# First two periods of an encoder-layer kernel reordered: two weight pieces held for two tiles, transfers placed ahead of powers on GpSimd, later loads of the x rows

## The edit

The order of the opening and of period 1 is rewritten; the arithmetic is the same.

- The v piece and the first channel piece go into buffers 0 and 1 of ring B, which are idle then, are cast once, and serve tiles 0 and 1 (`second_head`); they are written back after tile 1's v. The other pieces of these two periods still go through ring A.
- Loads of ring A are issued at named places (`ahead(0, n)`), not at each use; `ahead_before` puts two of them ahead of the powers of tile 0's third and fourth norm.
- The x rows of tile 0 move from SyncE's queue to GpSimd's, behind the channel piece 1; those of tile 1 and the sample inputs come within period 1. The memory tokens load later, into a part of `xbuf` in place of a ring buffer.
- The stores of memory keys and values and of the folded query weights wait until the piece `mo0` has landed (`behind`), save the first pair.
- The v of tile 1 is computed between the products and transposes of tile 0's second norm; FFN units follow after two channel pieces, then 3 for each piece.

```diff
@@
 SMP = ("q0", "q1", "sk", "sv", "mo0", "mo1")
-CASTS = {"in_v": 2, "out0": 2, "out1": 2}
-CASTS.update({"in_c%d" % m: 2 for m in range(4)})
+CASTS = {"out0": 2, "out1": 2}
+CASTS.update({"in_c%d" % m: 2 for m in range(1, 4)})
 CASTS.update({"gu%d" % j: 2 for j in range(11)})
@@
     ST = sample_tile(NT)
-    sa = ["in_v"]
-    sb = []
+    sa = []
+    sb = ["in_v", "in_c0"]
     for t in range(NT):
-        sa += ["in_c%d" % m for m in range(4)] + ["out0", "out1"]
+        sa += ["in_c%d" % m for m in range(1 if t < 2 else 0, 4)] + ["out0", "out1"]
         if t == 0:
-            sa += ["mk0", "mk1", "qT0", "qT1", "mv0", "mv1", "mo0", "mo1", "in_v"]
+            sa += ["mk0", "mk1", "qT0", "qT1", "mv0", "mv1", "mo0", "mo1"]
             sb += ["gu%d" % j for j in range(11)] + (DN if NT > 1 else [])
@@
-    def use(self, name, q=0, ahead=None):
+    def use(self, name, q=0, ahead=None, keep=False):
         i = self.used[q]
         assert self.seqs[q][i] == name, (i, self.seqs[q][i], name)
         self.used[q] += 1
-        if (q, i) in self.back:
-            s = i % RING[q]
-            e = self.mark("back%s%d" % ("AB"[q], s), q, i, by=16)
-            self.at["back", name] = e
-            self.stored[q, i] = e
-            self.put("back", q, i, name)
+        if (q, i) in self.back and not keep:
+            self.write_back(q, i)
         self.ahead(q, i + (RING[q] - 2 + q if ahead is None else ahead))
         return q, i
+
+    def write_back(self, q, i):
+        name = self.back[q, i]
+        e = self.mark("back%s%d" % ("AB"[q], i % RING[q]), q, i, by=16)
+        self.at["back", name] = e
+        self.stored[q, i] = e
+        self.put("back", q, i, name)
+
+    def ahead_before(self, unit, q, upto):
+
+        n = len(self.order)
+        self.ahead(q, upto)
+        new = self.order[n:]
+        del self.order[n:]
+        k = self.order.index(unit)
+        self.order[k:k] = new
@@
     def mem(self, pn, n):
-        self.piece["mem", pn, n] = self.use("%s%d" % (pn, n))
+        self.piece["mem", pn, n] = self.use("%s%d" % (pn, n), 0, 0)
         for q in range(2):
             self.take(("mem", pn, n, q))
             e = self.mark("mem", pn, n, q)
             i = self.lend("scr", ("mem", pn, n, q), "kv_out", pn, n, q)
             self.mark("kv_copy", pn, n, q)
             self.give(("mem", pn, n, q), self.mark("kT", pn, n, q))
-            self.at["kv_out", pn, n, q] = self.mark("kv_out%d" % i, pn, n, q, by=16)
+            self.kv_slot[pn, n, q] = i
         self.end(self.piece["mem", pn, n], e)
         self.put("mem", pn, n)
+    def kv_store(self, pn, n):
+        for q in range(2):
+            self.at["kv_out", pn, n, q] = self.mark("kv_out%d" % self.kv_slot[pn, n, q], pn, n, q, by=16)
+        self.put("kv_store", pn, n)
+
     def fold_q(self, n):
-        self.piece["fq", n] = self.use("qT%d" % n)
+        self.piece["fq", n] = self.use("qT%d" % n, 0, 0)
         for dm in range(8):
             self.take(("fq", n, dm))
             e = self.mark("fq", n, dm)
             self.give(("fq", n, dm), self.mark("qk_copy", n, dm))
         self.end(self.piece["fq", n], e)
+        self.put("fq", n)
+
+    def fold_q_store(self, n):
         self.at["fold_out", "qk%d" % n] = self.mark("fold_out%d" % n, by=16)
-        self.put("fq", n)
+        self.put("fold_q_store", n)
     def fold_o(self, n):
-        self.piece["fo", n] = self.use("mo%d" % n)
+        self.piece["fo", n] = self.use("mo%d" % n, 0, 0)
         for i in range(8):
@@
         self.put("setup")
         self.load_xT(0)
-        self.ahead(0, 2)
-        self.put("load_mem")
+        self.ahead(1, 1)
+        self.ahead(0, 3)
         self.take("bias0")
         self.take("bias1")
         self.marks("bias bss bsb")
         self.give("bias0", self.at["bsb",])
         self.give("bias1", self.at["bss",])
         self.put("bias")
-        pc = use("in_v")
+        self.pc_v = use("in_v", 1, 0, keep=True)
         for j in range(4):
-            self.v(0, j, pc)
+            self.v(0, j, self.pc_v)
             self.vs(0, j)
             if j:
                 self.vn(0, j - 1)
         self.vn(0, 3)
-        for m in range(4):
-            self.c(0, m, use("in_c%d" % m), False)
-            if m == 0:
-                self.load_ln(0)
-                for j in range(4):
-                    self.load_x(0, j)
-        pc = [use("out0"), use("out1")]
+        self.pc_c0 = use("in_c0", 1, 0, keep=True)
+        self.c(0, 0, self.pc_c0, False)
+        self.load_ln(0)
+        self.c(0, 1, use("in_c1", 0, 0), False)
+        self.ahead(0, 4)
+        self.load_x0()
+        self.c(0, 2, use("in_c2", 0, 0), False)
+        self.ahead(0, 5)
+        self.put("load_mem")
+        self.c(0, 3, use("in_c3", 0, 0), False)
+        self.ahead(0, 6)
+        pc = [use("out0", 0, 0), use("out1", 0, 0)]
         for j in range(4):
             self.pr(0, j, 0, pc)
-            if j > 1:
-                self.xf(0, j - 2, 0)
+        self.ahead_before(("pr", 0, 2, 0), 0, 8)
+        self.xf(0, 0, 0)
         self.mem("mk", 0)
+        self.kv_store("mk", 0)
+        self.ahead(0, 9)
+        self.xf(0, 1, 0)
+        self.mem("mk", 1)
+        self.ahead(0, 10)
+        self.load_ln(1)
         self.xf(0, 2, 0)
-        self.mem("mk", 1)
+        self.fold_q(0)
+        self.ahead(0, 11)
         self.xf(0, 3, 0)
-        self.load_ln(1)
-        self.fold_q(0)
         self.fold_q(1)
+        self.ahead(0, 12)
+        self.load_xT(1)
         self.zone = range(4, 8)
         self.sc(0, 0, None)
         self.sc(0, 1, None)
         self.mem("mv", 0)
+        self.ahead(0, 13)
+        self.ahead(1, 2)
         self.pf(0, 0)
@@
         self.pf(0, 2)
         self.zone = range(8)
+        self.put("behind", (0, 12))
+        for u in (("mk", 1), ("mv", 0), ("mv", 1)):
+            self.kv_store(*u)
+        self.fold_q_store(0)
+        self.fold_q_store(1)
         self.fold_o(0)
         self.pf(0, 3)
         self.fold_o(1)
-        self.load_xT(1)
-        self.ahead(1, 1)
-        for j in range(4):
-            self.pr(0, j, 1, None)
-            if j > 1:
-                self.xf(0, j - 2, 1)
-        self.load_ln(2)
-        for j in range(4):
-            self.load_x(1, j)
-        for n in ("c_xs", "c_xsT"):
-            self.mark(n, by=16)
-        self.put("load_sample")
         prev, done = [0, 1, 2, 3], []
         for t in range(1, NT + 1):
             self.period(t, prev, done)
             done, prev = prev, [0, 1, 2, 3] + ([4] if t == ST else [])
         assert self.used == [len(x) for x in self.seqs], (self.used, [len(x) for x in self.seqs])
+
+    def second_head(self):
+
+        self.pr(0, 0, 1, None)
+        self.pr(0, 1, 1, None)
+        self.v(1, 0, self.pc_v)
+        self.v(1, 1, self.pc_v)
+        self.vs(1, 0)
+        self.vs(1, 1)
+        self.vn(1, 0)
+        self.pr(0, 2, 1, None)
+        self.vn(1, 1)
+        self.xf(0, 0, 1)
+        self.v(1, 2, self.pc_v)
+        self.v(1, 3, self.pc_v)
+        self.vs(1, 2)
+        self.vs(1, 3)
+        self.vn(1, 2)
+        self.vn(1, 3)
+        self.write_back(*self.pc_v)
+        self.write_back(*self.pc_c0)
+        self.ahead(1, 3)
+        self.ahead(0, 14)
+        self.pr(0, 3, 1, None)
+        self.xf(0, 1, 1)
+        self.c(1, 0, self.pc_c0, False)
+        self.xf(0, 2, 1)
+        self.c(1, 1, self.use("in_c1"), False)
+        self.xf(0, 3, 1)
@@
-        pc = use("in_v")
...
+        if t == 1:
+            self.second_head()
+            f(4)
+        else:
...
-        for m in range(4):
+        for m in range(2 if t == 1 else 0, 4):
             self.c(t, m, use("in_c%d" % m), smp)
             step()
-            f(2)
+            f(3 if t == 1 else 2)
+            if t == 1 and m == 2:
+                for j in range(4):
+                    self.load_x(1, j)
         while steps:
@@
             self.pr(t, j, 0, pc)
-            f(2)
+            f(3 if t == 1 and j > 1 else 2)
             if j:
@@
             self.load_xT(t + 1)
+        if t == 1:
+            self.load_ln(2)
+            for n in ("c_xs", "c_xsT"):
+                self.mark(n, by=16)
+            self.put("load_sample")
         for n in {ST - 2: ("q0", "q1", "sk"), ST - 1: ("sv", "mo0", "mo1")}.get(t, ()) if ST > 3 else {ST - 1: SMP}.get(t, ()):
@@
-        memb = rings[1][2][:, 0:2048].rearrange("p (k m) -> p k m", k=8)
+        memb = xbuf[1][:, 3, :].bitcast(BF16).rearrange("p (k m) -> p k m", k=8)
         KT = flat(hT[:, 0:4, :]).rearrange("p (c m) -> p c m", c=8)
@@
                         i.then_inc(sem[("c_x", "c_gc", "c_gb", "c_u")[g]], 1)
-                        if g == 0:
+                        if g == (3 if m == 0 and t < 2 else 0):
                             b = bank(("c", t, m, "b"))
@@
                     dve.wait_ge(*at("silu", t, f))
-                    if t == 0:
-                        for n in range(2):
```

(64 more changed lines are left out.)

## The computation

```python
z = x @ w_in                                    # 1024 -> 2560, split into u, v, gb, gc, xin
v = layernorm(v)                                # per head of 128
a_out = u * (einsum('hij,bnjhc->bnihc', masked(w_s), v) + b_s)   # blocks of 128 rows
cx = gc * xin
b_out = gb * conv3(cx)                          # causal, depthwise, width 3
x = layernorm(ALPHA * x + concat(a_out, b_out) @ w_out)
mk, mv = mem @ w_mem_k, mem @ w_mem_v           # 256 memory tokens, also outputs
p = softmax((x @ w_q) @ mk.T / 16)              # 4 heads of 256
x = layernorm(ALPHA * x + (p @ mv) @ w_mem_o)
x = layernorm(ALPHA * x + (silu(x @ w_gate) * (x @ w_up)) @ w_down)   # 2816 wide
```

## Where the time went without the edit

| what | value |
|---|---|
| time before, median of 3 runs | 3422.66 us (3417.8 to 3879.55) |
| the profiled execution's own time | 3407.09 us |
| span of the slowest core (core 5) | 3405.5 us; cores 3366.7 to 3405.5 |
| TensorE busy | 3276.0 us, 96% of the span |
| VectorE / ScalarE / GpSimd busy | 56% / 26% / 10% |
| DMA of 0 to 320 us | 59.43 MB, mean 186 GB/s, nearly all of the span's slices at 9 tenths |
| TensorE busy from 500 to 3380 us | 2835.99 of 2880.00 us |

### Profiler output for the unedited kernel

One profiled execution on the slowest core, in us unless ns is written; L12 is line 12 of the kernel. 1 busy time (PEld: TensorE's weight loads), 2 busy tenths in 40 slices (PEclk: granted clock), 3 DMA queues, 4 the chain that ended last, 5 costly groups with the idle time before them and its releaser, 6 DMA issues.

```text
span 3405.5 us, 48420 instructions; the slowest of 8 cores (3366.7 to 3405.5 us)
## 1 busy us (share of the span) xinstructions
PE 3276.0 (96%) x16808; PEld 1537.0 (45%) x16808; DVE 1903.9 (56%) x3430; ACT 880.9 (26%) x1687; POOL 338.1 (10%) x355
## 2 busy tenths in 40 slices
PE   6897999999989999999999999999999999999998
PEld 2443444444444444444344444444444444444443
DVE  4454554655646466555465656655565665656463
ACT  1421322223122221322222223132322323232220
POOL 1111101101001010010000101000010100001000
PEclk9788999999999999999999999999999999999999
DMA  9799799478574845445346454545545354644443
GB/s 174 139 231 192 161 235 222 163 207 223 189 176 155 206 158 198 155 167 199 111 152 217 144 200 145 198 165 181 173 149 207 140 193 166 210 151 159 179 153 121
DMA packets 95741, 601.45 MB, mean 177 GB/s; under 512 B 10992, under 2 KB 13168, under 8 KB 35408
## 3 DMA queue, kind: packets, MB, share of 16 engines
q1 hardware_dynamic: 82272, 507.17, 42.5%
q0 software_dynamic: 11808, 87.17, 16.1%
q10 hardware_dynamic: 1424, 4.02, 0.4%
HBM read 620.58 MB, written 71.18 MB: 203 GB/s over the span
## 4 chain that ended last, share of the span: by engine, by line
PE 86%; DMA 9%; DVE 2%; issue 1%; POOL 1%; ACT 0%; DVEq 0%; SPq 0%; POOLq 0%; ACTq 0%
PE bank L971 33%; PE bank L992 17%; PE bank L865 12%; PE bank L908 12%; PE bank L951 6%; DMA ringA<-wpk 3%; PE bank L847 3%; DMA ringB<-wsc 2%; PE bank L920 1%; DMA wsc<-ringA 1%; DMA wsc<-ringB 1%; DMA ringB<-wpk 1%; PE bank L932 1%; POOL rs L1529 1%; DVE xbuf L1231 0%
## 5 line engine op out<-in xcount | busy, mean ns | idle before, releaser
L971 PE MATMUL bank<-feat,ringB 128*128 128x512 bf16 x5632 | 1259.5, 380 | 9.7 <-DMA ringB<-wpk 3.2
L971 PEld LDWEIGHTS bank<-feat,ringB 128*128 128x128 bf16 x5632 | 550.9, 98 | 677.6 <-issue 28.6
L992 PE MATMUL bank<-ringB,hT 128*128 128x512 bf16 x2696 | 615.8, 381 | 17.3 <-DMA ringB<-wsc 17.1
L1276 DVE TENSOR_TENSOR hT<-bank,scr 128x512 bf16<-128x512 f32 x352 | 238.4, 690 | 542.5 <-PE bank L971 333.7
L908 PE MATMUL bank<-ringA,F 128*128 128x512 bf16 x1984 | 456.1, 383 | 22.3 <-DMA ringA<-wpk 17.0
L865 PE MATMUL bank<-feat,ringA 128*128 128x512 bf16 x2048 | 473.0, 383 | 3.2 <-DMA ringA<-wpk 3.2
L1400 ACT ACTIVATE row<-xbuf 128x1024 bf16<-128x1024 f32 x128 | 135.3, 1057 | 1060.3 <-DVE xbuf L1247 1060.3
L992 PEld LDWEIGHTS bank<-ringB,hT 128*128 128x128 bf16 x2696 | 260.1, 98 | 328.6 <-issue 32.9
L1529 POOL TENSOR_TENSOR rs<-ve,mhalf 128x1 f32<-128x1 f32 (+1 forms) x130 | 186.0, 1431 | 1744.5 <-DVE ve L1238 1744.5
L865 PEld LDWEIGHTS bank<-feat,ringA 128*128 128x128 bf16 x2048 | 199.1, 99 | 235.2 <-issue 20.1
L908 PEld LDWEIGHTS bank<-ringA,F 128*128 128x128 bf16 x1984 | 192.4, 99 | 247.9 <-issue 39.6
(11 more groups left out here) (137 smaller groups left out, 2144.0 us busy)
## 6 DMA issues: line engine op xcount, KB each, us to landing
ringB<-wsc SPq DMA_DIRECT2D x205, 1024.0 KB, 6.1
ringA<-wsc SPq DMA_DIRECT2D x103, 1024.0 KB, 7.1
ringA<-fsc SPq DMA_DIRECT2D x62, 1024.0 KB, 10.4
ringB<-wpk POOLq DMA_DIRECT2D x34, 1024.0 KB, 15.6
xbuf<-x_prompt SPq DMA_DIRECT2D x64, 512.0 KB, 9.1
y_prompt<-xbuf SPq DMA_DIRECT2D x64, 512.0 KB, 3.1
ringA<-wpk POOLq DMA_DIRECT2D x22, 1024.0 KB, 20.5
ringB<-wsc SPq DMA_DIRECT2D x25, 768.0 KB, 6.0
```

The costliest lines, as they stand in the source:

```text
L971: i = e.matmul(b[:, :], lhsT=w[:, o:o + 128], rhs=FF[:, kc, :], start=kc == 0, stop=kc == 7)
L992: i = e.matmul(b[0:rows(j), :], lhsT=h_of(j)[:, kf, :], rhs=w[:, o:o + 512], start=kf == 0, stop=kf == NKF - 1)
L1276: e.tensor_tensor(out=hT[:, f, :], in0=bank(("gu", t, f, 1)), in1=sg[:, 0:512], op=ALU.mult).then_inc(sem["h"], 1)
```

## A guess before measuring

Only waits of the first 320 us, where DMA feeds TensorE, could go; from 500 us TensorE is busy nearly throughout. Waits 36, plus clock 5, minus stores 3, gave 38 us off: 3384 us, range 3350 to 3412.

## On the chip

The kernel now needs 1.2% less time.

The kernel became faster: the ratio of its time to that of the kernel before is 0.9883, 95% interval 0.9861 to 0.9905, which is 40 us of 3417.8 us. Its undisturbed executions took 3373.33 and 3374.17 us, beside 3405.22 to 3422.66 us before; some executions of both kernels ran in a slower state of the chip, in which the cores of a die stand at a lower clock (0.81 on cores 4 to 7 in one of 3971.4 us after the change), and they are left out of the ratio.

What follows compares the result with a forecast made beforehand.

Steps and rivals of the forecast that it cites:

- priced at 13 us: Opening and period 1: two casts fewer free 13 us of DMA time; with 16 us from the filled hole, about 29 us.
- The out pieces' wait of 17.0 us goes: Tile 1, DMA full: TensorE's 17.0 us wait for out pieces goes, as about 29 us of DMA time comes free.
- The wait of 11.4 us behind the hole in the DMA goes: Opening, after 80 to 100 us: the memory products' 11.4 us wait goes once GpSimd's loads stand ahead of the powers.
- Tile 1's v fills the norms' wait of 7.4 us: First 320 us: TensorE's 7.4 us wait for the norms is filled by tile 1's v.
- The first wait, 17.3 us, stays: Start of the kernel: the 17.3 us wait for the v piece stays, being still the second transfer from the start.
- 5 us from the clock: Opening and period 1: fewer gaps may raise the clock of 0.65 and 0.81 somewhat, an estimated 5 us gained.
- 3 us lost to write-backs and held stores: Gate and up loads: stores pushed later into them, one load waiting for the v piece's write-back, cost 3 us.
- The way to end slower: Period 1: held stores and two write-backs crowd it, GpSimd's wait holds loads and powers; 3460 us, slower at 0.04.
- the three waits: First 320 us: waits for memory products, out pieces and norms go, 11.4 + 17.0 + 7.4, about 36 us.

## Review

### Why the prediction was right, and where its terms were off

Forecast were 38 us off, to 3384 us in a range of 3350 to 3412 us; measured were 40 us off (ratio 0.9883, interval 0.9861 to 0.9905), 3373 to 3374 us. The bound was read rightly: only the first 350 us, where DMA feeds TensorE, could change. Take as a mark the first down product of tile 0's FFN, up to which TensorE does the same work in both kernels: the kernel is 35.6 us sooner there (350.3 to 314.7 us in the median core) and no sooner behind it. One transfer sets this mark. On every core of both kernels TensorE waits for the second of tile 1's two out pieces (the weights `w_out`), and the mark comes 54.0 to 55.0 us behind its landing before and 60.5 to 61.9 us after. It landed at 294.6 us before and lands at 253.0 us after, in the mean of the cores.

**The main cause that the runs show is that two weight pieces of 1 MB are cast once and held for two tiles, in a stretch where the DMA engines are always busy.** It was priced at 13 us, from 6.2 us of cast time a MB. With two such casts added to the changed kernel, into memory that nothing reads, the first down product came 16.9 us later and the ratio went to 0.9938 (0.9919 to 0.9958). With the same two casts cut to 64 of 4,096 columns in the kernel before, and all its write-backs kept, it came 14.2 us sooner, at a ratio of 0.9972 (0.9960 to 0.9985), which is 9.5 us of the whole time. That is a quarter to a half of the 35.6 us, from both sides, and the largest part that was measured.

The rival was the write-back: the out pieces of tile 1 go into buffers whose last piece must first be written back, and one wait of GpSimd for a write-back was 33 us on core 1. When the x rows of tile 1 alone were moved later in the kernel before, so that SyncE sent the write-backs sooner (the first by 28.6 us in the mean of the cores), that one landed 12.9 us sooner, the out pieces still came 12 to 18 us late on all cores, and the first down product came 6.8 us sooner, at a ratio that is not told apart from none (0.9991, 0.9972 to 1.0010). On core 1 the wait of 33 us fell to 3.7 us, and the load behind it, issued 28.4 us sooner, landed 0.5 us sooner: here a load that was issued sooner into full DMA engines landed hardly sooner. On six of the 8 cores, though, the wait stayed at 22.6 to 39.3 us, so the write-back is shown not to decide on core 1, and its share of the gain is not measured by itself. The two also hang together: with the two casts cut short, the wait of 27.9 to 39.7 us fell to 0 to 18.4 us without any write-back being taken away.

Point by point:

- *The out pieces' wait of 17.0 us goes.* This term is half right in its place: in the mean of the cores the wait fell from 15.9 to 8.1 us, and 9.7 us are left on the slowest core. A wait of 5.4 us for a channel piece ahead of it, which no term counted, went whole. With the casts put back, the gate and up pieces became 12.5 us late, and the wait for the out pieces stayed as it was. The size held all the same; our reading is that DMA time in a full stretch costs whichever transfer TensorE needs next.
- *The wait of 11.4 us behind the hole in the DMA goes.* It is the wait of the fold of the queries (the prediction called it the memory products). The cause was right: with the loads put back behind the powers on GpSimd, the DMA share of 80 to 100 us fell from 0.83 to 0.31 on core 1 and the first down product came 7.5 us later (ratio 0.9913, 0.9890 to 0.9937). The term was over-sized: with its piece on time the fold waits 8.5 us for VectorE, whose copies of the memory keys stand behind four norms in its order. This wait was worth less than its length, since the next releaser stood close behind.
- *Tile 1's v fills the norms' wait of 7.4 us.* With v put behind the norms, the first down product came 4.3 us later (ratio 0.9902, 0.9883 to 0.9921). The term was over-sized: 1.5 of the 7.4 us belong to tile 0's first norm, between whose products v does not stand.
- *The first wait, 17.3 us, stays.* The step failed, and the sum did not notice. Before, SyncE sent the x rows of tile 0 at 1.1 to 2.4 us, having nothing to wait for, and they shared the DMA engines with the v piece; without them the first v product starts at 21.8 us, not 27.4. With the rows put back at the start it went to 27.0 us again, and the first down product stayed where it was (313.8 and 314.7 us), since after the change the norms wait for the rows instead. The Trainium skill (DMA: Bandwidth & Descriptors, section "Issuing engines are not separate DMA queues") says that transfers of all issuing engines run on the same 16 DMA engines and interleave; these 5.2 us, which SyncE's rows cost GpSimd's piece, agree.
- *5 us from the clock.* TensorE's busy time for the same work up to the first down product fell by 12.0 us in the mean of the cores (268.2 to 256.2), and by 8.1 us on the six that did not stand at a clock of 0.81 before the change (cores 4 and 5 did). On core 1 the granted clock stood at the 1.2 GHz level for 51.2 us up to there before and for 37.5 us after, each time behind a wait. So the busy time was under-sized; how much of it became a gain is not shown, since the mark hangs on a landing.
- *3 us lost to write-backs and held stores.* Not seen: on core 1 the gate and up pieces came 0.7 us late in all, up to 320 us. The way to end slower, in which GpSimd waits for write-backs in period 1, did not come: up to the mark it waits for none on any core. (Two more waits of 17.0 us would have given 3457 us, not the 3460 us stated.)

The parts measured one by one at the mark, 14.2 to 16.9 us for the casts, 7.5 for the loads, 4.3 for v and -0.9 for the first x rows, add up to 25 to 28 of the 35.6 us. The cores of one run lie 8 to 19 us apart there, so a few us in each are uncertain, and that they add is an assumption. The other 8 to 10.5 us stay open, and more with the casts at the 9.5 us of the ratio. The later load of tile 1's x rows may hold some of it, with 6.8 us at the mark and none that is sure in the ratio; holding the stores back was not tried alone. So it is in part luck that 38 came so near to 40: the three waits were put at 36 us, and undoing what should remove them measured 26 to 29.

### What to carry to other kernels

In a stretch where the DMA engines are always busy, price a change by the DMA time that it takes away (MB times the measured time of a MB), not by the wait that the profile names: the wait that disappears can be another one, and a load issued sooner can land hardly sooner (28.4 us and 0.5 us here). Find the transfer that sets a later mark, and watch its landing: here every run moved the mark as it moved the second out piece. Look for loads that stand behind computation on their issuing engine; closing a hole in the DMA pays, but only until the next engine's wait behind it. A gain at one early row, such as the first product's start, is worth nothing until it is seen again at a later mark that both kernels share.

### What the runs showed of the hardware

GpSimd's queue, which for the most part casts float32 weights to bf16, took 6.2 us of all 16 DMA engines for each MB (35.28 MB in 68.8% of 320 us). Two casts of 1 MB in a full stretch moved the first down product of tile 0's FFN by 14.2 us when taken out and by 16.9 us when put in.

On the slowest core before, TensorE's granted clock stood at 0.81 while it was busy without a break, and a core of the same die in the same window was at full speed. From 60 to 80 us, core 5, then core 6:

```profile
60.00:80.00 20.00, 20.00 (x80) 8.40 (x79) 11.96 (x22) 1.90 (x4) 1.05 (x2) 0.81 1.03 178
```

```profile
60.00:80.00 20.00, 19.61 (x94) 8.78 (x93) 14.17 (x24) 1.79 (x3) 2.58 (x3) 1.00 1.03 185
```

In this profile cores 4 and 5 alone showed this, between 51 and 212 us and not again. It lies between the two levels of 1.2 and 2.4 GHz (0.5 and 1.0). The Trainium skill (TensorE: Matmul & The Clock Gate, Part 1) tells of a peak-current limiter that takes a whole die to 13/16 of the clock; the size agrees. That it takes the whole die does not agree here, as cores 6 and 7 were not held; in the execution of 3971.4 us named with the result, all four cores of that die show 0.81. It made core 5's profile a poor stand-in for the others where the clock was read from it.
